# A transformer layer on one core: squares of the first norm summed by PE, and the opening of the first feed-forward sub-layer reordered

## What was changed

Before the first feed-forward sub-layer, the norms of all four groups now sum their squares on PE, over eight feature tiles each, in place of DVE's `square_sum`; DVE squares the first two groups itself, ACT the other two. The norm of group 1 stands ahead of the first product; those of groups 2 and 3 move back to jobs 5 and 6. The load of group 1's x goes ahead of weight unit 2. SiLUs and products of the opening run two at a time or in another order among the splits and block sums. In the first pair of both sub-layers, the fourth block's low halves come after the next bank's read, and its high halves after the next pair's weight scaling. The products leave their f32 result in place, so that it needn't be rebuilt (`full_again` goes). The zero pads and the scan mask of the heads are written by POOL instead of DVE, and the masks are loaded and spread in the down stage instead of the opening.

```diff
@@ -632,7 +632,7 @@
         POOL_BUFS = (W[0], GG)
         M0, TMP0, MIX0 = 8, 16, 18
         Y0 = 0
-        mask_raw = hidf[:, 21 * T:21 * T + 3 * C]
+        mask_raw = u1[:, 0:3 * C]
         p_raw = hidv[:, KD:KD + G * KP, 0, :]
         p_split = hid[:, KD:KD + G * KP, 1, :]
...
@@ -769,8 +771,8 @@
             def load(name, i, u, freed, at_start=False):
                 if freed is not None:
                     sp.wait_ge(freed_sem(freed[0]), freed[1])
-                if at_start and u in (4, 6):
-                    load_x(sp, u // 2 - 1)
+                if at_start and u in (2, 6):
+                    load_x(sp, 1 if u == 2 else 2)
                 fetch(plan.unit(name, i, u), plan.slot(name, u))
             def load_pair(name, p, before=None, kind=None):
...
@@ -955,6 +957,18 @@
                 lo(5)
                 lo(6)
+            def pads():
+                last = "ffn1_last"
+                b, uses = plan.job(last, 0, G * len(STAGES[last]["ks"]) - 1)
+                pool.wait_ge(bank_full[b], uses + 1)
+                pool.wait_ge(norm_full, CALLS.index(("pre", 1, 2)) + 1)
+                for a in (V[:, T:TP], Q[:, T:TP], K_[:, T:TP], att):
+                    nc.gpsimd.memset(a, 0.0).then_inc(pads_set, 1)
+                nc.gpsimd.memset(smask, 1.0).then_inc(pads_set, 1)
+                pool.wait_ge(pads_set, 5)
+                nc.gpsimd.memset(smask.rearrange("p (c t) -> p c t", t=C)[:, :, 0], 0.0).then_inc(pads_set, 1)
             for name in ORDER:
                 s = STAGES[name]
                 if name in BESIDE:
...
@@ -1057,25 +1073,26 @@
             def norm(c):
                 what, n, g = CALLS[c]
-                if c == 0:
+                if c >= 2:
+                    what2, n2, g2 = CALLS[c - 2]
+                    if what2 == "pre":
+                        pe.wait_ge(hfull_ready, PARTS * (G * n2 + g2 + 1))
+                    else:
+                        pe.wait_ge(x_updated, count_before(UPDATE_PARTS, n2, g2) + UPDATE_PARTS[n2])
+                if what == "pre" and n == 0:
+                    made, first = (own_squares, g) if g < 2 else (squares_ready, g - 2)
                     for k in range(KD):
                         if k % (KD // SQUARE_PARTS) == 0:
-                            pe.wait_ge(squares_ready, k // (KD // SQUARE_PARTS) + 1)
-                        mm = nc.tensor.matmul(rinv(c), ones, hq(0, 0)[:, k, :], start=(k == 0), stop=(k == KD - 1))
+                            pe.wait_ge(made, SQUARE_PARTS * first + k // (KD // SQUARE_PARTS) + 1)
+                        mm = nc.tensor.matmul(rinv(c), ones, hq(0, g)[:, k, :], start=(k == 0), stop=(k == KD - 1))
                     mm.then_inc(norm_full, 1)
                     return
                 if what == "pre":
-                    pe.wait_ge(sums_ready, G * n + g)
+                    pe.wait_ge(sums_ready, G * (n - 1) + g + 1)
                 else:
                     pe.wait_ge(ysq_added, y_adds(n, KD - 1, g))
-                if c >= 2:
-                    what, n, g2 = CALLS[c - 2]
-                    if what == "pre":
-                        pe.wait_ge(hfull_ready, PARTS * (G * n + g2 + 1))
-                    else:
-                        pe.wait_ge(x_updated, count_before(UPDATE_PARTS, n, g2) + UPDATE_PARTS[n])
                 nc.tensor.matmul(rinv(c), ones, ssq(g), start=True, stop=True).then_inc(norm_full, 1)
             def hid_rhs(base):
@@ -1227,7 +1244,8 @@
             pe.wait_ge(ones_loaded, 16)
             norm(0)
-            up(0, {(2, 2): calls(1), (3, 4): calls(2), (7, 0): calls(3)})
+            norm(1)
+            up(0, {(5, 4): calls(2), (6, 4): calls(3)})
             down(0, {(2, 9): calls(4), (4, 9): calls(5, 6), (6, 9): calls(7), (6, 15): calls(8)})
             turn("head0", 0, "G", mixer_rhs, h_wait(1), {(0, None): calls(9), (1, None): calls(10), (6, 6): calls(11)})
             with pe.Fori(1, HEADS + 1) as h:
...
@@ -1414,16 +1432,26 @@
                 high0 = first_highs(name)
-                silus(f, (4, 5))
-                t_high(2 * f, 2, (2, 4))
-                silus(f, (6,))
-                high0(3, 4)
-                silus(f, (7,))
-                t_high(2 * f, 3, (5, 6), (0,))
-                high0(5, 6)
-                t_high(2 * f, 3, (5, 6), (1,))
-                t_high(2 * f, 1, (1, 3))
-                t_high(2 * f, 4, (7, 8))
+                if f == 0:
+                    silus(f, (4,))
+                    t_high(0, 2, (2, 4))
+                    silus(f, (5,))
+                    high0(3, 4)
+                    t_high(0, 3, (5, 6))
+                    silus(f, (6,))
+                    t_high(0, 1, (1, 3))
+                    high0(5, 6)
+                    silus(f, (7,))
+                else:
+                    silus(f, (4, 5))
+                    t_high(2 * f, 2, (2, 4))
+                    silus(f, (6,))
+                    high0(3, 4)
+                    silus(f, (7,))
+                    t_high(2 * f, 3, (5, 6), (0,))
+                    high0(5, 6)
+                    t_high(2 * f, 3, (5, 6), (1,))
+                    t_high(2 * f, 1, (1, 3))
                 def turn(i, made=()):
@@ -1462,7 +1490,8 @@
                     return [(0, hidden_highs, i - 1, True), (1, odd_high_half, kk, 1, fold),
                             (2, odd_high_half, kk, 2, fold), (4, odd_store, kk, 1), (6, odd_store, kk, 2)]
-                turn(0)
+                turn(0, [(1, lambda f: t_high(2 * f, 4, (7, 8)))])
                 turn(1, even(1, 1))
                 turn(2, odd(2, 1))
                 turn(3, even(3, 2))
@@ -1591,6 +1620,10 @@
                         odd_high_half(f, FOLDS - 1, 2, fold)
                     if p == 1:
                         odd_store(f, FOLDS - 1, 2)
+                    if p == DOWN_PAIRS and q == 0:
+                        act.dma_start(mask_raw, masks).then_inc(masks_loaded, 16)
+                        ln_exp_tables()
                     if p == pairs - 1:
                         prep(end, 0, 4, 5, 6)
                     ahead(4)
...
@@ -2044,31 +2077,30 @@
                         ln_exp_tables()
                     gated_squares((n,))
-            squares(0, 0)
-            prep("ffn1_up0", 0, 0, 1)
+            prep("ffn1_up0", 0, 0, 1, 2)
             norm(0)
-            prep("ffn1_up0", 0, 2)
-            h_high(0, 0)
-            prep("ffn1_up0", 0, 3, 4)
-            squares(0, 1)
+            h_high(0, 0, (0, 1))
+            prep("ffn1_up0", 0, 3)
+            h_high(0, 0, (2,))
+            prep("ffn1_up0", 0, 4)
+            h_high(0, 0, (3,))
+            norm(1)
             prep("ffn1_up0", 0, 5, 6, 7)
-            norm(1)
             h_high(0, 1)
-            silus(0, (0,))
+            squares(0, 2)
+            silus(0, (0, 1))
             squares(0, 3)
             ln_exp_tables()
             norm(2)
             scale(UPS[0][1], 0)
             act.dma_start(lbl[:], lbT).then_inc(rest_loaded, 16)
-            act.dma_start(mask_raw, masks).then_inc(rest_loaded, 16)
             act.dma_start(invc[:], inv_count).then_inc(rest_loaded, 16)
             h_high(0, 2)
-            silus(0, (1,))
-            ln_exp_tables()
             norm(3)
+            first_highs(UPS[0][1])(0, 1)
             h_high(0, 3)
             silus(0, (2, 3))
-            first_highs(UPS[0][1])(0, 1, 2)
+            first_highs(UPS[0][1])(2)
             def head0_evac(g):
                 v_copy(g)
@@ -2142,8 +2174,7 @@
             def square_sum(p, g):
                 sq = hq(p, g)
-                if p or g != 2:
-                    dve.wait_ge(squares_ready, SQUARE_PARTS * (G * p + g + (0 if p or g > 2 else 1)))
+                dve.wait_ge(squares_ready, SQUARE_PARTS * (G * p + g - 1))
                 step(V_.tensor_tensor(sq[:, 0:4, :], sq[:, 0:4, :], sq[:, 4:8, :], ALU.add))
                 step(V_.tensor_tensor(sq[:, 0:2, :], sq[:, 0:2, :], sq[:, 2:4, :], ALU.add))
                 V_.tensor_tensor(ssq(g), sq[:, 0, :], sq[:, 1, :], ALU.add).then_inc(sums_ready, 1)
@@ -2288,16 +2319,16 @@
                     ba, uses_a = plan.job(name, 0, pos - 1)
                     b, uses = plan.job(name, 0, pos)
                     s = pair_buf[:, n % 2, :]
-                    dst = hid[:, t // 2, g, :]
+                    dst, full = hid[:, t // 2, g, :], hidv[:, KF - 2 + t // 2, g, :]
                     dve.wait_ge(bank_read[ba], uses_a + 1)
                     dve.wait_ge(bank_full[b], uses + 1)
-                    V_.scalar_tensor_tensor(out=s, in0=bank[b][:, 0:N], scalar=1.0 / WS, in1=s,
+                    V_.scalar_tensor_tensor(out=full, in0=bank[b][:, 0:N], scalar=1.0 / WS, in1=s,
                                             op0=ALU.mult, op1=ALU.mult).then_inc(bank_read[b], 1)
                     dve.wait_ge(bank_read[b], uses + 1)
                     if f:
                         dve.wait_ge(x_saved[g], saves(2, g))
```

(106 more changed lines are left out.)

## What the kernel has to compute

```python
x = x + 0.5 * rmsnorm(swiglu(rmsnorm(x, gains[0]), w_ffn1_gu, w_ffn1_down), gains[1])
h = rmsnorm(x, gains[2])                    # 8 heads of a gated linear recurrence, beside a pooling branch
...
x = x + rmsnorm(m @ w_out, gains[3])
x = x + 0.5 * rmsnorm(swiglu(rmsnorm(x, gains[4]), w_ffn2_gu, w_ffn2_down), gains[5])
...
x = x + rmsnorm(gate * e, gains[7])

def rmsnorm(x, g):
    y = x * rsqrt(mean(x * x, axis=-1) + EPS)
    return y * g
def swiglu(h, w_gu, w_down):                # 1024 -> 2 x 2816 -> 1024
    a, b = split(h @ w_gu, 2)
    return (silu(a) * b) @ w_down
```

## The kernel as it stood

| | before |
|---|---|
| three runs, us | 2372.84, 2371.15, 2369.41 (median 2371.15) |
| the profiled execution, us | 2371.32, its span 2369.2, mean clock 0.989 |
| PE busy | 2286.4 us (97%) |
| DVE busy | 1578.4 us (67%) |
| ACT busy | 1268.7 us (54%) |
| POOL busy | 1331.1 us (56%) |

### One profiled run, no edit

One profiled execution on the slowest core, in us unless ns is written; L12 is line 12 of the kernel. 1 busy time (PEld: TensorE's weight loads), 2 busy tenths in 40 slices (PEclk: granted clock), 3 DMA queues, 4 the chain that ended last, 5 costly groups with the idle time before them and its releaser, 6 DMA issues.

```text
span 2369.2 us, 54476 instructions
## 1 busy us (share of the span) xinstructions
PE 2286.4 (97%) x20418; PEld 1960.3 (83%) x20418; DVE 1578.4 (67%) x2629; ACT 1268.7 (54%) x2297; POOL 1331.1 (56%) x1013
## 2 busy tenths in 40 slices
PE   6999999999998999999989999999999999999998
PEld 5788888888886888888878888877888888888776
DVE  7887767635589777777982332388887776445845
ACT  7454555433675666666554334564555555335775
POOL 2587877767515555555645444304877777676120
PEclk9999999999999999999999999999999999999999
DMA  3123232343520111111111212321232223535202
GB/s 132 37 81 101 88 94 85 128 163 100 174 90 20 40 44 47 43 39 41 49 42 49 62 55 79 114 101 30 83 102 78 85 76 91 179 126 185 68 19 74
DMA packets 155236, 194.93 MB, mean 82 GB/s; under 512 B 13168, under 2 KB 102512, under 8 KB 155120
## 3 DMA queue, kind: packets, MB, share of 16 engines
q1 hardware_dynamic: 111920, 153.59, 20.6%
q10 hardware_dynamic: 43200, 39.83, 5.1%
HBM read 155.49 MB, written 37.88 MB: 82 GB/s over the span
## 4 chain that ended last, share of the span: by engine, by line
PE 62%; POOL 11%; DVE 10%; issue 7%; ACT 6%; DMA 3%; SPq 0%; ACTq 0%; POOLq 0%; DVEq 0%
PE bank L1049 15%; PE bank L1052 15%; PE bank L1051 15%; POOL ring L924 6%; PE bank L1016 4%; PE bank L1018 4%; PE bank L1017 4%; POOL ring L928 3%; DMA ring<-weights 2%; DVE hid L2156 2%; ACT ring L1365 1%; POOL wtmp L928 1%; DVE ops L2164 1%; PE bank L1181 1%; DVE ops L2211 1%
## 5 line engine op out<-in xcount | busy, mean ns | idle before, releaser
L1049 PE MATMUL bank<-ops,ring 128*128 128x264 f16 x4112 | 1140.0, 277 | 25.4 <-DVE work L2357 16.5
L1051 PE MATMUL bank<-ops,ring 128*128 128x264 f16 x4112 | 1139.3, 277 | 0.0
L1052 PE MATMUL bank<-ops,ring 128*128 128x264 f16 x4112 | 1139.3, 277 | 0.0
L924 POOL TENSOR_TENSOR ring<-ring 128x512 f16<-128x512 f32 (+1 forms) x492 | 650.8, 1342 | 291.8 <-ACT ring L1380 291.8
L1380 ACT ACTIVATE ring<-ring 128x512 f16<-128x512 f32 (+1 forms) x492 | 286.5, 614 | 515.4 <-POOL ring L928 511.5
L1049 PEld LDWEIGHTS bank<-ops,ring 128*128 128x128 f16 x4112 | 404.5, 98 | 97.5 <-issue 17.2
L1052 PEld LDWEIGHTS bank<-ops,ring 128*128 128x128 f16 x4112 | 403.7, 98 | 61.8
L1051 PEld LDWEIGHTS bank<-ops,ring 128*128 128x128 f16 x4112 | 403.7, 98 | 60.3
L909 POOL TENSOR_TENSOR ring<-wtmp,ring 128x512 f16<-128x512 f32 x107 | 132.2, 1241 | 345.6 <-ACT ring L1321 345.0
L1016 PE MATMUL bank<-hid,ring 128*128 128x264 f16 x1068 | 295.0, 276 | 2.4 <-issue 1.3
L1018 PE MATMUL bank<-hid,ring 128*128 128x264 f16 x1068 | 294.9, 276 | 0.0
(11 more groups left out here) (231 smaller groups left out, 3638.1 us busy)
## 6 DMA issues: line engine op xcount, KB each, us to landing
ring<-weights SPq DMA_DIRECT2D x363, 256.0 KB, 2.7
ops<-spill SPq DMA_DIRECT2D x16, 1056.0 KB, 6.7
ring<-weights SPq DMA_DIRECT2D x120, 128.0 KB, 2.4
spill<-hid ACTq DMA_DIRECT2D x42, 264.0 KB, 3.0
spill<-hid ACTq DMA_DIRECT2D x20, 528.0 KB, 5.0
ops<-spill SPq DMA_DIRECT2D x8, 792.0 KB, 5.0
hid<-xT SPq DMA_DIRECT2D x8, 528.0 KB, 8.4
hid<-out_x ACTq DMA_DIRECT2D x8, 528.0 KB, 8.8
```

The source lines that it names most:

```text
L924: nc.gpsimd.tensor_tensor(low(slot, kh), weight_source(name, k, kh), high(slot, kh), ALU.subtract)\
L1049: nc.tensor.matmul(out, whi, xhi, start=(kk == 0 and fresh(name, k)), stop=False, skip_group_check=True)
L1051: nc.tensor.matmul(out, whi, xlo, start=False, stop=False, skip_group_check=True)
L1052: mm = nc.tensor.matmul(out, wlo, xhi, start=False, stop=end, skip_group_check=True)
```

## Timing with the edit

About level: a run takes 0.2% less time than it did.

Over 11 runs the changed kernel took 2366.39 us in the median (2361.84 to 2372.24) beside 2371.15 us for the kernel before (2369.31 to 2372.9); the ratio is 0.998, 95% interval 0.9971 to 0.9989. That is 4.8 us less, outside the range of the forecast. The profiled execution took 2367.95 us.

What follows compares the result with a forecast made beforehand. Before the first loop of pairs runs steadily, handovers from DVE and ACT to PE were taken as the bound. The terms -19.6 + 7.2 + 1.7 + 3 - 1.5 - 1.5 gave -10.7 us: 2360.5 us, range 2353 to 2368.

Steps and rivals of the forecast that it cites:

- five places in the opening, the first pairs and the head seam: Terms of the sum: -19.6 + 7.2 + 1.7 + 3 - 1.5 - 1.5 = -10.7 us, from the opening to the head seam.
- 19.6 us were lost there to waits and low clock: Opening: 176 matmuls too few start in three stretches against the steady rate, worth 19.6 us, counted as won back.
- the norms on PE would cost 7.2 us inside the stream: Opening: two norms summed on PE inside the matmul stream, 3.6 us each at the full clock, add 7.2 us.
- 1.7 us ahead of it: Ahead of the first product: a third norm on PE, mostly in time PE waits anyway, delays by 1.7 us.
- 3 us of the first pair's wait would stay: First pair: some of PE's wait stays because the last product still needs the fourth block's halves; 3 us left for it.
- the next pairs give 1.5 us: Pairs after the first: their smaller waits may give 1.5 us.
- The head seam: At the head seam DVE loses fills in front of the sums PE needs; counted as 1.5 us gained.
- The way to slower: PE's norms run at the low rate, later DVE work holds the first pair's banks: 2376 us; slower had chance 0.06.

## Afterwards

### Why the prediction was wrong: the opening came out near its sum, and a table load dropped at the third seam has no term in the sum

**The main cause.** The forecast was 10.7 us faster, at 2360.5 us; measured were 4.8. What took the gain is a call that ACT lost. The kernel before loads, ahead of the norms of each of the three seams between its four sub-layers, one table set with both Ln and Exp, by one call that all three seams run through. In a hunk of the diff that is not printed above, the change moves this call into the branch of the second seam and gives the first seam another, and the seam after the second feed-forward sub-layer is left with none. There ACT now loads a table, in 1.28 us, for each Ln and each Exp of six norms, twelve loads in the place of one, and DVE waits for the norms: 12.2 us for their Exp, where it waited 5.0. With that load alone put back into the changed kernel the time was 2363.07 us, 10.2 us under the kernel before, which took 2373.23 us in the same set of runs (7.1 to 15.0 us less by the 95% interval, 4 runs); with that load alone left out of the kernel before, the time rose by 7.0 us to 2380.21 us. The Trainium skill says in "ScalarE: Activation LUTs", section "Table sets: the hidden batching unit", that one set, natural_log_exp_and_others, holds both functions, so that Ln followed by Exp needs one load. With the call in place the traces agree: one load serves six such pairs. Without it they do not: each pair took two loads, so here the single load came only where the program asked for that set.

**The step that failed.** The prediction summed five places in the opening, the first pairs and the head seam, and took everything behind them as carried through to the end. It never asked what the moved load does at the third seam. That term is missing. It measured 5.4 us with the load put back (10.2 in place of 4.8) and 7.0 us with the load left out. With the load put back the forecast of -10.7 us stands beside -10.2 us. That this is so near is partly luck: a gain of 3.4 us and a loss of 5.4 us, both below and neither in the sum, partly cancel in the trace.

**The opening.** The prediction said that 19.6 us were lost there to waits and low clock, that the norms on PE would cost 7.2 us inside the stream and 1.7 us ahead of it, that 3 us of the first pair's wait would stay and the next pairs give 1.5 us: 9.2 us in all. The traces show 8.9 us behind the opening. Two norms took 3.72 us each (forecast 3.6). The first product began at 16.50 us instead of 15.91, so the norm put ahead of it cost 0.6 us, not 1.7. In the first pair PE still waits 3.4 us for a product on DVE and 0.6 us for the fourth block's halves; the size is near the 3 us left for it, but the halves, which the prediction gave as the reason, are the smaller part. So the total came nearer than its terms.

**The head seam.** The zero pads, taken off DVE, were counted with 1.5 us. The difference between the traces grows from 8.5 to 10.4 us there, 1.9 us. No run moved the pads alone.

**What was not counted on the good side.** The later place of the fourth block's halves holds in the second feed-forward sub-layer too, and the difference between the traces grows by 3.4 us there. With the halves put back in their old places, on top of the restored load, the traces lost 4.4 us in the first sub-layer and 3.6 us in the second. The prediction had the mechanism and looked for it in one place of two.

**What took some back.** In the profiled execution of the changed kernel 5.4 us of the gain went in the last pairs of the second down stage, where PE waited 3.9 us for weights that GpSimd splits and the clock fell to 0.91 in one stretch of 20 us. Shortening GpSimd's sums in the down stages to their first 128 columns made the changed kernel 7.8 us faster, but also the kernel before 5.9 us; the 1.9 us between them are within the intervals, so a loss that the change itself causes is not shown. An earlier PE alone does not explain it: with the fourth block's halves put back the kernel was only 0.7 us ahead of the one before at 2050 us, and 5.7 us went in these pairs all the same. The cause stays open.

**The way to slower.** It needed norms on PE at the low clock and held banks in the first pair, 2376 us. The granted clock was 1.00 from 20 to 60 us, and the norms inside the stream ran at the full rate.

### What to carry to other kernels

When a call moves from behind a branch into it, list every case that ran through it, and price each: here three seams shared one line, and the one that lost it paid 5 to 7 us, more than the 1.9 us seen at the head seam. A table load, a wait or a fill that looks like an accessory in the diff belongs in the sum with its count and with who waits for it. And when a helper serves two stages, look for the gain in both.

### What the runs showed of the hardware that was not expected

- Without that call ahead of the norms, Ln and Exp each got a load of their own, at 1283 ns every time, also where a Ln came right after an Exp: two norms in a row took 6.9 us in place of 1.6. The next activation began within 0.02 us of a load's end (2200.75 + 1.28, then 2202.05).
- The copies and squares between the norms caused no load: all twelve stand at the norms.
- The same kernel spread differently from one set of runs to the next: the kernel before over 3.6 us in 11 runs, 6.0 us in 19 and 8.3 us in 14. The changed kernel spread over 10.4 us in 11 runs, and over 5.8 us in 6 with lighter sums on GpSimd. The source of the spread was not isolated.
